# Residual and partial sums brought back in halves of 1 MB, and a split of the block sums' three operations

**Trace summary.** How to read it: one execution, slowest core, us unless ns; L and a number is a source line. 1 busy time by engine, 2 the same in 40 slices (tenths; PEclk the granted TensorE clock), 3 DMA queues, 4 the chain that set the end, 5 groups by cost and what they waited for, 6 DMA issues and landing times.

```text
span 1914.2 us, 37507 instructions
## 1 busy us (share of the span) xinstructions
PE 1835.3 (96%) x14824; PEld 1810.9 (95%) x14824; DVE 1510.2 (79%) x2321; ACT 1066.4 (56%) x1539; POOL 291.9 (15%) x372
## 2 busy tenths in 40 slices
PE   6999998999999999979999999979999999999896
PEld 6999998998999999979999999979999999999896
DVE  7889976768589799758689798857785897988575
ACT  6656655445456565545466565634544665656353
POOL 0011011340110110202110101113202101011022
PEclk9999999999999999989999999989999999999898
DMA  5656679522345765884355766883223656659641
GB/s 168 155 152 180 149 192 268 155 80 67 117 138 144 182 173 154 231 193 143 125 141 137 197 162 155 240 206 109 78 89 111 166 149 184 165 154 259 163 136 46
DMA packets 80545, 297.16 MB, mean 155 GB/s; under 512 B 9136, under 2 KB 11472, under 8 KB 79104
## 3 DMA queue, kind: packets, MB, share of 16 engines
q1 hardware_dynamic: 52576, 184.87, 30.5%
q0 software_dynamic: 27808, 110.03, 26.6%
HBM read 267.00 MB, written 25.74 MB: 153 GB/s over the span
## 4 chain that ended last, share of the span: by engine, by line
PE 78%; DMA 11%; DVE 7%; issue 3%; ACT 1%; POOL 0%; DVEq 0%; SPq 0%; POOLq 0%; ACTq 0%
PE main L751 19%; PE main L717 18%; PE main L756 10%; PE main L913 8%; PE aux L751 7%; DMA w_lo<-weights_dram 4%; DMA x<-d_part 4%; PE aux L913 4%; PE aux L756 4%; PE aux L1015 2%; DMA x<-x_spill 2%; PE main L806 2%; PE aux L717 1%; PE aux L963 1%; DVE w_lo L1676 1%
## 5 line engine op out<-in xcount | busy, mean ns | idle before, releaser
L751 PE MATMUL main<-part_hi,w_hi 128*128 128x260 f32 x1296 | 330.1, 285 | 10.2 <-DVE tmp L1835 6.4
L751 PE MATMUL main<-part_lo,w_hi 128*128 128x260 f32 x1296 | 327.5, 284 | 0.0
L751 PEld LDWEIGHTS main<-part_hi,w_hi 128*128 128x128 f32 x1296 | 245.9, 190 | 13.5 <-DVE tmp L1835 8.4
L756 PE MATMUL main<-part_hi,w_lo 128*128 128x260 f32 x1296 | 218.0, 286 | 39.0 <-DMA w_lo<-weights_dram 39.0
L751 PEld LDWEIGHTS main<-part_lo,w_hi 128*128 128x128 f32 x1296 | 245.7, 190 | 0.0
L1153 ACT ACTIVATE w_hi<-tau 128x1024 fp32r<-128x1024 f32 x104 | 110.3, 1060 | 217.0 <-PE main L756 192.4
L756 PEld LDWEIGHTS main<-part_hi,w_lo 128*128 128x128 f32 x1296 | 182.7, 191 | 40.9 <-DMA w_lo<-weights_dram 40.9
L621 POOL DMA_DIRECT2D w_lo<-weights_dram x104 | 92.4, 889 | 813.2 <-ACT w_lo L1141 813.2
L717 PE MATMUL main<-part_hi,w_hi 128*128 128x260 f32 x944 | 192.7, 285 | 2.0 <-DVE tmp L1719 2.0
L751 PE MATMUL main<-sig,w_hi 128*128 128x260 f32 x1280 | 187.2, 290 | 4.5 <-issue 4.5
L717 PE MATMUL main<-part_hi,w_lo 128*128 128x260 f32 x944 | 190.0, 283 | 0.0
(11 more groups left out here) (326 smaller groups left out, 4542.9 us busy)
## 6 DMA issues: line engine op xcount, KB each, us to landing
raw<-weights_dram SPq DMA_DIRECT2D x344, 512.0 KB, 3.7
w_lo<-weights_dram POOLq DMA_DIRECT2D x104, 512.0 KB, 6.4
d_part<-tmp POOLq DMA_DIRECT2D x64, 260.0 KB, 5.2
x<-d_part POOLq DMA_DIRECT2D x8, 2080.0 KB, 16.7
x_spill<-x POOLq DMA_DIRECT2D x6, 1040.0 KB, 4.7
x<-x_spill POOLq DMA_DIRECT2D x3, 2080.0 KB, 12.2
x<-x_in_dram SPq DMA_DIRECT2D x4, 520.0 KB, 6.9
x<-tmp POOLq DMA_DIRECT2D x4, 520.0 KB, 3.7
```

The lines of the kernel that those rows point to most:

```text
L751: pe.matmul(ps, hi_w[:, w], xx(k), start=(start and k == 0 and b == 0), stop=False, skip_group_check=True)
L756: last = pe.matmul(ps, lo_w[:, k * P:(k + 1) * P], hi_x(k), start=False, stop=(stop and k == KH - 1), skip_group_check=True)
```

**Old kernel.**

| | before |
|---|---|
| median of 3 runs (lowest to highest) | 1915.42 us (1915.09 to 1916.64) |
| the profiled execution's own time, and its span | 1915.94 us, 1914.2 us |
| TensorE, matmul (PE) | 1835.3 us busy, 96% |
| VectorE (DVE) | 1510.2 us, 79% |
| ScalarE (ACT) | 1066.4 us, 56% |
| GpSimd (POOL) | 291.9 us, 15% |
| gate transfer, w_lo<-weights_dram, 512 KB, 104 times | 6.4 us to landing (median) |
| residual, x<-x_spill, 2080 KB, 3 times | 12.2 us |
| partial sums, x<-d_part, 2080 KB, 8 times | 16.7 us |

**Computes.**

```python
def swiglu(x, wg, wu, wd):
    return (jax.nn.silu(x @ wg) * (x @ wu)) @ wd

def layer(x, p, buf, h0):
    x = x + 0.5 * swiglu(rms_norm(x, n_ffn1[i]), w_ffn1_gate[i], w_ffn1_up[i], w_ffn1_down[i])
    mix, v, new_buf, hT = hybrid_mix(rms_norm(x, n_mix[i]), buf, h0, ...)
    x = x + mix
    x = x + 0.5 * swiglu(rms_norm(x, n_ffn2[i]), w_ffn2_gate[i], w_ffn2_up[i], w_ffn2_down[i])
    gate = jax.nn.sigmoid(rms_norm(x, n_ple[i]) @ w_ple_gate[i])
    x = x + gate * (p @ w_ple_proj[i])
    return x, v, new_buf, hT
```

**Patch.** The residual and the two d_part buffers come back in two halves of four feature tiles each (q = 0, 1), each half with a semaphore of its own, issued at other tiles of the last chunk than before. On VectorE the first operation of the block sums stays ahead of c22; inside the loop over tiles the other two are issued behind lo12. `reload_s` becomes a list of two semaphores, and those who waited for it wait for both, or, at the end of a block, for the half that they read.

```diff
--- before.py
+++ after.py
@@ -311,7 +311,7 @@
         d_second = sem("d_second")
         d_out = [sem(f"d_out{b}") for b in range(4)]
         spilled = sem("spilled")
-        reload_s = sem("reload_s")
+        reload_s = [sem(f"reload_s{q}") for q in range(2)]
         bd_zero = sem("bd_zero")
         p1_copy = sem("p1_copy")
         u2_copy = sem("u2_copy")
@@ -562,7 +562,8 @@
                     pool.wait_ge(sg_ev, 2 * MT * l)
                     pool.wait_ge(stc, MT * 2 * l)
                     pool.wait_ge(pst, MT * 3 * l)
-                pool.wait_ge(reload_s, 48 * (2 * l + 1))
+                for q in range(2):
+                    pool.wait_ge(reload_s[q], 48 * (2 * l + 1))
                 pool.memset(sum3_home[:, 0:2 * MT * P], 0.0).then_inc(bd_zero, 1)
                 pool.wait_ge(bd_zero, l + 1)
                 pool.dma_start(ln[:, :, :], ln_in[l]).then_inc(par_s, 16)
@@ -633,6 +634,18 @@
 
                 pool.dma_start(d_part[c, :, j, :], T(b)).then_inc(d_out[b], 16)
 
+            def bring(f, q):
+
+                h = slice(q * KH, (q + 1) * KH)
+                pool.dma_start(x[:, h, :], (x_spill if f else x_in)[:, h, :]).then_inc(reload_s[q], 16)
+
+            def add(f, c, q):
+
+                h = slice(q * KH, (q + 1) * KH)
+                pool.wait_ge(reload_s[q], 48 * f + 16 * (c + 1))
+                pool.dma_start(x[:, h, :], d_part[c, :, h, :], accum_op=ALU.add,
+                               max_dma_last_dim=8 * TOK).then_inc(reload_s[q], 16)
+
             def gates(l, which):
 
                 f = 2 * l + which
@@ -663,17 +676,17 @@
                             first_out(t - 2)
                         if c == DOWN_CHUNKS and t == 5:
                             pool.wait_ge(unit, n + 2 * DOWN_PAIRS)
-                            pool.dma_start(x[:, :, :], x_spill if f else x_in).then_inc(reload_s, 16)
+                            bring(f, 0)
                         if c == DOWN_CHUNKS and t == 6:
+                            bring(f, 1)
+                        if c == DOWN_CHUNKS and t == 7:
                             for b in range(4):
                                 pool.wait_ge(d_out[b], 16 * sent_by(f, b))
-                            pool.wait_ge(reload_s, 48 * f + 16)
-                            pool.dma_start(x[:, :, :], d_part[0], accum_op=ALU.add,
-                                           max_dma_last_dim=8 * TOK).then_inc(reload_s, 16)
-                        if c == DOWN_CHUNKS and t == 7:
-                            pool.wait_ge(reload_s, 48 * f + 32)
-                            pool.dma_start(x[:, :, :], d_part[1], accum_op=ALU.add,
-                                           max_dma_last_dim=8 * TOK).then_inc(reload_s, 16)
+                            add(f, 0, 0)
+                        if c == DOWN_CHUNKS and t == 8:
+                            add(f, 0, 1)
+                            add(f, 1, 0)
+                            add(f, 1, 1)
                     n, G = n + 2 * tiles_of(c) + 2, G + 2 * tiles_of(c) + 2
 
             for l in range(DEPTH):
@@ -1592,10 +1605,17 @@
                     dve.wait_ge(lead_copy, 16 * (f + 1))
                 if f:
                     dve.wait_ge(spilled, 32 * f)
-                a, b = (0, 2) if c == 0 else (2, 0)
+                a = 0 if c == 0 else 2
                 to = sum_raw(i)
                 dve.tensor_tensor(to[:, 0:2, :], v[:, 0:4:3, :] if c == 0 else v[:, 1:3, :],
                                   v[:, a + 1:a + 2, :].broadcast_to([P, 2, HALF]), ALU.subtract).then_inc(sh_raw, 1)
+
+            def sums_raw2(f, c, i):
+
+                at = 3 * sums_of(f, c, i) - 3
+                v = sum_raw(KH - 1) if c == 0 and i == 0 else four(tmp[:, 2:4, :])
+                a, b = (0, 2) if c == 0 else (2, 0)
+                to = sum_raw(i)
                 dve.wait_ge(sh_raw, at + 1)
                 dve.scalar_tensor_tensor(to[:, 2, :], v[:, a, :], -1.0, to[:, SUM_AT[c][1], :],
                                          ALU.mult, ALU.subtract).then_inc(sh_raw, 1)
@@ -1862,8 +1882,15 @@
                         if not last and t >= pairs and k % 2:
                             dve.wait_ge(hf_s, products_of(l, h) + t - pairs + 1)
                             sums_raw(f, c, k // 2)
+                            dve.wait_ge(sh_raw, 3 * sums_of(f, c, k // 2) - 2)
+
+                    def tile_sums2(t):
+                        k = whole - tiles + t
+                        if not last and t >= pairs and k % 2:
+                            sums_raw2(f, c, k // 2)
                         if first and t == 2:
                             sums_raw(f, c, 0)
+                            sums_raw2(f, c, 0)
 
                     def tile_sums_lo(t):
                         k = whole - tiles + t
@@ -1914,6 +1941,7 @@
                         tile_sums(g - 1)
                         c22(g)
                         lo12(n + 2 * g + 2, S + g + 1)
+                        tile_sums2(g - 1)
                         lo_b(n + 2 * g + 2, S + g + 1)
                         c11(g + 1)
                         c21(g)
@@ -1940,6 +1968,7 @@
                         down_lo(d + 1, 2)
                         hidden(t)
                         tile_sums(t)
+                        tile_sums2(t)
                         h_lo(t)
                         tau_next((tau3, tau4))
                         tile_sums_lo(t)
@@ -1958,8 +1987,9 @@
                         hidden(t)
                         h_lo(t)
                         lo(d + 2, 2)
-                        dve.wait_ge(reload_s, 48 * (f + 1))
                         for j in range(XT):
+                            if j % KH == 0:
+                                dve.wait_ge(reload_s[j // KH], 48 * (f + 1))
                             dve.wait_ge(unit, d + j + 1)
                             dve.tensor_tensor(halves(T(j % 2)), pair(down_bank(G, which, c, j)), halves(rstd_b[:, :]),
                                               ALU.mult).then_inc(down_ev, 1)
```

**Estimate beforehand.** TensorE was taken to bound the kernel (96% busy), waiting for gate transfers near each feed-forward block's end. Gains of 49 - 5 + 3 = 47 us took 1915.4 to about 1868 us, between 1858 and 1886.

**Effect.** Change in run time: -2.8%.

The kernel takes 1862.43 us after the change (median of four runs, 1862.08 to 1863.38), against 1915.32 us before: a ratio of 0.9723, 95% interval 0.9706 to 0.9740, or 52.9 us less. The profiled execution took 1863.38 us, with a span of 1861.7 us.

A forecast was written before the change was run, and what follows sets the result against it.

The forecast's parts named there:

- The main cause: Near each feed-forward block's end: TensorE waits for w_lo gates behind 2 MB adds, 39.0 us in nine; freeing them gains 49.
- The slow matmuls behind each wait: Last block, before the seventh-product sum: 8.2 + 4.1 = 12.3 us lost, slower matmuls included; four blocks about 49 us.
- The charge for the last gate: Last tile's gate, behind a 1 MB half add: 1 to 2 us wait per block, 5 us charged in all.
- The gain from the earlier c22: Block sums moved on VectorE free the bank sooner: 3 us taken of TensorE's 6.4 us in nine short waits.
- No new wait for x: Block end: remaining 3 MB of adds end about 1803; first half of x, wanted near 1813 less 12, is complete earlier.
- The slower way: Transfers collide in full engines, last gate keeps its wait, residual some 15 us late per block: about 1925 us; slower 0.03.

**Why the prediction was right, with two terms mis-sized.**

The forecast was 1868 us, between 1858 and 1886; the kernel took 1862.43, 52.9 us less than before.

- **The main cause was named rightly.** The forecast said that TensorE waits for the gate transfers of the last two tiles of each feed-forward block, which complete the low part of the gate weights (w_lo), because they stand behind 2 MB adds, and that the change frees them. TensorE's waits for w_lo fell from 39.0 to 2.1 us. With the transfers changed alone and VectorE's order as before, the kernel took 1863.77 us, so they carry all but about 1 us of the gain.
- **The slow matmuls behind each wait belong to the price.** The forecast read the loss in the last block from VectorE's idle time ahead of c22, the sum that frees TensorE's bank (8.2 + 4.1 us), and not from the waits alone, and made 49 us of four blocks. Measured are 36.9 us of waits and 14.1 us of shorter matmul time, 51.0 in all. After the first wait of that block the granted clock was 0.50, that is 1.2 of 2.4 GHz, where it had been 1.00. The Trainium skill's page "TensorE: Matmul & The Clock Gate", Part 1, names the same two clocks, the lower one for an engine that has idled; the trace agrees. That four blocks came to about four times the last one is partly luck: the last block waits 8.8 us, the two middle ones 10.4 and 10.1, the first 8.0.
- **The charge for the last gate was mis-sized.** The forecast left 1 to 2 us of wait per block, 5 us in all with slow matmuls, since 1 MB of adds still goes out ahead of the last tile's gate. In the last block that add was issued 8.4 us ahead of the gate and landed 3.8 us after the gate was issued; the gate landed 7.3 us after issue, 1.6 us before TensorE wanted it. Of the 2.1 us of waits for w_lo that are left, 1.9 belong to the start of the kernel. This term was about 0 in place of 5, and it is most of the 5.6 us between the forecast and the time.
- **The gain from the earlier c22 seems mis-sized the other way.** The forecast took 3 us of the 6.4 us of short waits. In the trace they fell by 1.1 us, to 5.3. With the sums moved alone the kernel took 1914.20 us against 1915.98, which is 1.8 us less; the interval, 0.6 to 4.0 us, does not exclude 3. The forecast itself noted that VectorE is nearly full there: c22 came 1.5 us earlier in one tile, but the operation that ends the round came at 90.61 us against 90.56, and the wait moved on to the next tile.
- **No new wait for x came.** The forecast had the adds done about 1803 us on the old time scale, and the first half of x done before it is wanted near 1801. The gate of the tile before the last was issued 40.0 us earlier after the change (1719.52 against 1759.54), so these are 1763 and 1761 on the new scale. The last half add landed at 1758.8, and VectorE first used x at 1760.88. The first half of x, the only one wanted then, had landed at 1751.5, and the second, landed at 1758.8, is first used at 1774.55.
- **The slower way was not added up rightly.** The forecast priced it at about 1925 us, with the last gate's wait kept and x some 15 us late in each block. By its own terms only the first gate's 4 x 8.2 = 33 us would then be gained and up to 4 x 15 = 60 lost, which makes about 1942 us. Neither part came true: after the change the last gate had no wait left and x came in time.

Halves matter because they let the adds be divided between the two sides of the last gate, and not by their size as such. With whole transfers and each add one tile later, the first add put 2 MB ahead of the last gate and the kernel took 1895.90 us; with halves, but again 2 MB of them ahead of that gate, 1896.78 us. With whole transfers and both adds behind the last gate, the gates were free, but VectorE waited 43.8 us for x and the kernel took 1901.77 us. With halves in the old order it took 1910.71 us. Of the placements that were run, only 1 MB ahead of the last gate and 3 MB behind it meets both ends: the gate lands in time, and the residual does. The semaphore of its own that each half has was not needed for this in the last block, as all of x had landed at 1758.8, before VectorE first used it at 1760.88.

The behaviour of the queue follows from these numbers. A gate of 512 KB lands 6.4 us after issue as a rule (median of 104). It took 14.7 us when it was issued 8.5 us behind a 2 MB add from the same engine, and 7.3 us when it was issued 8.4 us behind a 1 MB add. In the last block the gates landed just behind the add that was issued ahead of them: 3.3 us behind it in the kernel before (both gates), 3.1 us with a whole add one tile later, 2.8 us with two halves ahead and 3.5 us after the change.

That the transfer engines are merely full does not explain it: their share was 1.01 to 1.06 between 1748 and 1787 us before, and 0.97 to 1.06 between 1720 and 1750 after, where the last gate took 7.3 us. The Trainium skill's page "DMA: Bandwidth & Descriptors", section "Queues, rings and completion order", says that a transfer engine goes round between the queues that have work, and says of the queues of SyncE and ScalarE that it takes the descriptors of a ring in their order. The trace shows the like for GpSimd's queue: its gates came behind its adds, while five weight loads of the same size that SyncE issued from 1752 to 1781 us in the kernel before landed in 5.8 to 8.9 us. These were slowed as well, from a median of 3.7 us over the kernel, but not to the 15 to 17 us of the gates.

What stays open is why halves in the old order were still about 5 us faster than the kernel before. The waits for w_lo fell by 3.4 us there and the matmul time by 2.7 us, and it is the two middle blocks that waited less (8.2 us each); no run isolates the reason.

**What to carry to other kernels.**

When a transfer that TensorE waits for shares its issuing engine's queue with bulk transfers, count the bytes issued ahead of it, and move the bulk behind it; cutting the bulk into pieces helps only as far as it moves bytes to the other side. Then look up when the bulk itself is needed, since a delay that frees the small transfer can come back as a wait for the large one. Read the price of a wait from the distance between products or from the total of matmul time, not from the wait alone, and do not count a wait as gained when the engine that ends it has no idle time of its own.

**What was not expected of the hardware.**

TensorE ran part of the time at the lower clock also behind a wait of 2.5 us, which came 12 us after one of 6.3 us (granted clock 0.67 over the 4.7 us that followed), so that wait cost 4.1 us by VectorE's idle time.

A 1 MB add that shares the queue with others takes nearly as long from issue to landing as a 2 MB add did (14.3 us median against 16.7). Several are in the queue at once: the four of the last block landed 12 to 18 us after issue, but only 7 to 11 us after one another.
